# Router's logits ahead of the token transposes, and the first expert step's tokens from products instead of a gather

## The chip, the cores and the metric

The kernel runs on one core of one Trainium2 chip. The metric is the device time of one execution, in microseconds (us). The profile names the engines PE (TensorE matmul), PEld (TensorE weight load), DVE (VectorE), ACT (ScalarE), POOL (GpSimd) and SP (SyncE, which here only issues DMAs). TensorE's granted clock is given as a share of 2.4 GHz: 1.00 is 2.4 GHz, 0.50 is 1.2 GHz.

## The reference

Two decoder layers run for 256 prompt tokens and 8 sample tokens, 264 in all, with 1024 channels, in float32. What matters here is the end of the second layer: a cross-attention, then a top-2-of-8 expert block.

```python
x = x + rmsnorm(cross_attend(h, mem_k[l], mem_v[l], wq, wo), norm_x_post[l])
h = rmsnorm(x, norm_ffn_pre[l])
# moe_swiglu:
logits = h @ router                               # 264 x 8
top_v, top_i = lax.top_k(logits, 2)
w = softmax(top_v)
for e in range(8):                                # each expert: 1024 -> 3584 -> 1024
    out += gates[:, e] * ((silu(h @ wg[e]) * (h @ wu[e])) @ wd[e])
x = x + rmsnorm(out, norm_ffn_post[l])
```

## The kernel before

Every engine has its own program, written out by hand; semaphores order them. No scheduler moves anything: what stands first in an engine's block is issued first, and a waiting instruction holds up all that is behind it on that engine. Activations lie transposed (channels on partitions, 264 tokens along the free axis): `XT` is the residual stream and `HT` the normalised one, each in eight chunks of 128 channels.

**Weights in two parts.** A float32 weight is split into a rounded high part (ACT, `fp32r`) and the rest (DVE: weight minus high part). PE multiplies high by high, high by low and low by high. Both parts lie in `weight_parts` (`wr_`), a ring of four quarters of 128 x 1024.

**The expert loop** (L1404 on PE, L1820 on ACT, L2484 on DVE, L542 on SP) has eight steps here, one per expert, each for up to 128 tokens. A step takes 84 quarters; for each, ACT makes the high part (L1830), DVE the low part (L2509) and PE does six products (L1422 to L1424, L1431 to L1433). SP keeps seven 1 MB slots of raw weights filled (L552). It starts when `rounds_ready` is set, and loads a slot again when `lo_made` says that it is used up.

**Between the second attention and the loop** the work is small and mostly serial. ACT takes the root of the last norm (L1514), DVE inverts it (L1906) and scales the eight chunks (L1911, semaphore `normed`). PE turns the tokens to rows (L1353, tiles `htok`), ACT copies them out to `h_tok` (L1799), POOL writes them to HBM as `h_rows` (L735). PE computes the logits (L1359), DVE finds the top two (L2387 to L2396) and a mask (L2402), ACT takes the exponential for the gates (L1801), PE counts places (L1372, L1374, tile `posn`), and DVE makes a table of who goes where (L2415 to L2425, then `rounds_ready`). For step 0 DVE makes `pick`, a 0/1 matrix of tokens by places (L2442), computes the rows where each token's result will lie (L2464 to L2479), and copies out the indices that PE made from `pick` (`slots`, L1380; `slots_out`, L2456). POOL then gathers the picked rows from `h_rows` (L739), PE turns them back (L1386), ACT rounds them to `xe_hi` (L1807), and DVE makes `xe_lo` (L2450). Beside the gather, PE turns `XT` into rows (L1399) and ACT copies them to `x_tok` (L1816), which only the end of the kernel reads. Two products of zeros (L1364) clear banks 4 and 5 and set `quarter_used`, for which ACT's first high part waits.

**At the end of each attention** PE reads the sample tokens' cached values (L1219), DVE copies the result of the four heads from bank 7 into `o_tm` (L2227), and PE turns it (L1225).

## Time and profile before

| what | value |
|---|---|
| time, median of 3 runs | 2107.33 us (2101.82 to 2109.88) |
| the profiled execution's own time | 2101.9 us |
| its span in the trace | 2100.3 us |
| PE busy | 1978.5 us, 94% of the span |
| DVE busy | 1477.2 us, 70% |
| ACT busy | 1240.6 us, 59% |
| mean granted TensorE clock | 0.959 |
| chain that ended last | PE 86%, DVE 5%, DMA 3%, ACT 2% |

The page cuts the span into 40 slices of 52.5 us. In most of them PE is busy nine tenths or more. The slice from 1050 to 1103 us has 6 tenths of PE, and the DMA engines move 101 GB/s in it. There the second attention ends and the experts begin; from the next slice on the DMA engines move 363 to 389 GB/s until the last expert is loaded.

### The profile page before, as it was taken

To read this page: it belongs to the slowest core of one execution; us is meant where nothing else is said; L and a number is where in the kernel's file an instruction comes from. 1 tells how busy PE (TensorE), PEld (TensorE's weight loads), DVE (VectorE), ACT (ScalarE), POOL (GpSimd) and SP (SyncE) were. 2 spreads that over 40 slices of the span, in tenths; PEclk is the share of its full clock that TensorE was granted. 3 is DMA by queue.
4 is the path that set the end of the run, shared out by engine and by line. 5 is a ranking of instruction groups with operands and counts; after the bars stand their busy time and mean duration, and the time that the engine had idled before them with its cause. 6 is when DMAs were issued, how large, how long until landed. Compare 5 with 4: busy or idle time off the path is not lost.

```text
span 2100.3 us, 30112 instructions
## 1 busy us (share of the span) xinstructions
PE 1978.5 (94%) x10773; PEld 1629.8 (78%) x10773; DVE 1477.2 (70%) x2164; ACT 1240.6 (59%) x1681; POOL 127.6 (6%) x163
## 2 busy tenths in 40 slices
PE   7989999999999999879968999999999999999996
PEld 5774646967999998777657888888888888888874
DVE  2404536563765376466447999999999999999997
ACT  3331433533554464353337888878888887888875
POOL 2000101001000000220010000000000000000210
PEclk9999998989999999889888999999999999999998
DMA  6333666645655534865529999999999999999992
GB/s 153 127 112 120 201 220 230 245 172 175 222 181 171 171 121 157 261 234 231 181 98 379 377 373 385 363 389 367 383 375 373 377 374 380 372 386 371 373 389 101
DMA packets 236095, 560.25 MB, mean 267 GB/s; under 512 B 10662, under 2 KB 13954, under 8 KB 236006
## 3 DMA queue, kind: packets, MB, share of 16 engines
q1 hardware_dynamic: 213422, 474.87, 63.0%
q0 software_dynamic: 22592, 84.26, 11.9%
q8 instruction: 55, 0.90, 0.2%
q14 instruction: 26, 0.21, 0.0%
HBM read 529.57 MB, written 29.62 MB: 266 GB/s over the span
## 4 chain that ended last, share of the span: by engine, by line
PE 86%; DVE 5%; DMA 3%; issue 2%; ACT 2%; POOL 0%; ACTq 0%; DVEq 0%; POOLq 0%
PE banks L1431 9%; PE banks L1433 9%; PE banks L1432 9%; PE banks L815 6%; PE banks L890 5%; PE banks L1422 5%; PE banks L1424 5%; PE banks L1423 5%; PE banks L863 5%; PE banks L864 5%; PE banks L865 5%; PE banks L846 2%; PE banks L910 2%; PE banks L847 2%; PE banks L852 2%
## 5 line engine op out<-in xcount | busy, mean ns | idle before, releaser
L2509 DVE TENSOR_TENSOR weight_parts<-arena,weight_parts 128x1024 fp32r<-128x1024 f32 x672 | 805.2, 1230 | 63.7 <-ACT weight_parts L1830 33.0
L1830 ACT ACTIVATE weight_parts<-arena 128x1024 fp32r<-128x1024 f32 x672 | 701.0, 1061 | 145.9 <-PE banks L1433 92.5
L1431 PE MATMUL banks<-weight_parts,token_parts 128*128 128x512 f32 x896 | 356.4, 398 | 7.9 <-DVE weight_parts L2509 7.9
L1433 PE MATMUL banks<-weight_parts,token_parts 128*128 128x512 f32 x896 | 350.3, 391 | 0.0
L1432 PE MATMUL banks<-weight_parts,token_parts 128*128 128x512 f32 x896 | 349.6, 390 | 0.0
L1480 ACT ACTIVATE weight_parts<-arena 128x1024 fp32r<-128x1024 f32 (+1 forms) x158 | 161.0, 1035 | 197.2 <-PE banks L865 60.2
L1881 DVE TENSOR_TENSOR weight_parts<-arena,weight_parts 128x1024 fp32r<-128x1024 f32 (+1 forms) x158 | 184.1, 1193 | 112.6 <-ACT weight_parts L1480 112.1
L863 PE MATMUL banks<-token_parts,weight_parts 128*128 128x264 f32 x736 | 212.6, 289 | 6.3 <-DVE arena L1931 5.9
L864 PE MATMUL banks<-token_parts,weight_parts 128*128 128x264 f32 x736 | 211.0, 287 | 0.0
L865 PE MATMUL banks<-token_parts,weight_parts 128*128 128x264 f32 x736 | 211.0, 287 | 0.0
L1431 PEld LDWEIGHTS banks<-weight_parts,token_parts 128*128 128x128 f32 x896 | 168.8, 188 | 45.0 <-DVE weight_parts L2509 11.9
L1433 PEld LDWEIGHTS banks<-weight_parts,token_parts 128*128 128x128 f32 x896 | 168.6, 188 | 36.1
L1432 PEld LDWEIGHTS banks<-weight_parts,token_parts 128*128 128x128 f32 x896 | 169.0, 189 | 33.0
L1422 PE MATMUL banks<-weight_parts,token_parts 128*128 128x512 f32 x448 | 176.0, 393 | 2.0 <-DVE weight_parts L2509 2.0
L1424 PE MATMUL banks<-weight_parts,token_parts 128*128 128x512 f32 x448 | 174.4, 389 | 0.0
L1423 PE MATMUL banks<-weight_parts,token_parts 128*128 128x512 f32 x448 | 174.4, 389 | 0.0
L863 PEld LDWEIGHTS banks<-token_parts,weight_parts 128*128 128x128 f32 x736 | 140.8, 191 | 11.0 <-DVE arena L1931 6.3
L815 PE MATMUL banks<-arena 128*128 128x264 f32 (+1 forms) x592 | 136.3, 391 | 7.8 <-DVE arena L1911 4.4
L864 PEld LDWEIGHTS banks<-token_parts,weight_parts 128*128 128x128 f32 x736 | 140.5, 191 | 0.0
L865 PEld LDWEIGHTS banks<-token_parts,weight_parts 128*128 128x128 f32 x736 | 140.2, 190 | 0.0
L815 PEld LDWEIGHTS banks<-arena 128*128 128x128 f32 (+1 forms) x592 | 111.2, 189 | 33.2 <-issue 8.9
L890 PE MATMUL banks<-arena 128*128 128x512 f32 x256 | 112.3, 594 | 0.5 <-DMA arena<-in_xa_wk 0.5
(471 smaller groups left out, 2663.5 us busy)
## 6 DMA issues: line engine op xcount, KB each, us to landing
arena<-in_moe_w_gate SPq DMA_DIRECT2D x112, 1024.0 KB, 7.4
arena<-in_moe_w_up SPq DMA_DIRECT2D x112, 1024.0 KB, 7.6
arena<-in_moe_w_down SPq DMA_DIRECT2D x112, 1024.0 KB, 7.3
arena<-in_ev_w_in SPq DMA_DIRECT2D x18, 1024.0 KB, 5.1
arena<-in_cache_mem_k POOLq DMA_DIRECT2D x16, 1024.0 KB, 10.8
arena<-in_cache_mem_v POOLq DMA_DIRECT2D x16, 1024.0 KB, 7.3
arena<-in_od_w_in SPq DMA_DIRECT2D x16, 1024.0 KB, 5.6
arena<-in_ffn_w_gate SPq DMA_DIRECT2D x10, 1024.0 KB, 5.1
```

The lines of the kernel that those rows point to most:

```text
L815: last = mm(b[0:m, 0:T], w[:, k, i * P:i * P + m], rhs[:, k0 + k, :], start=(k0 + k == 0), stop=(k0 + k == kchunks - 1))
L863: mm(b[:, 0:T], hi[:, part], hi_x(c), start=(c == 0), stop=False)
L864: mm(b[:, 0:T], hi[:, part], lo_x(c), start=False, stop=False)
L865: last = mm(b[:, 0:T], lo[:, part], hi_x(c), start=False, stop=(c == chunks - 1))
L1422: mm(out, xh, hi[:, cols], start=(s == 0 and i == 0), stop=False)
L1423: mm(out, xh, lo[:, cols], start=False, stop=False)
L1424: last = mm(out, xl, hi[:, cols], start=False, stop=(s == NSL - 1 and i == 3))
L1431: mm(out, xh, hi[:, cols], start=(c == 0), stop=False)
L1432: mm(out, xh, lo[:, cols], start=False, stop=False)
L1433: last = mm(out, xl, hi[:, cols], start=False, stop=(c == DC - 1))
L1830: f(wr_[:, q % QRING, 0, :], quarter(q), ACT.Copy).then_inc(S("hi_made"), 1)
L2509: TT(wr_[:, q % QRING, 1, :], quarter(q), wr_[:, q % QRING, 0, :].bitcast(F32), ALU.subtract) \
```

## The change

Five edits, cut to their core in the diff below.

1. PE turns `XT` into rows (new tile name `xtok`) right after the last square sums, and ACT copies those to `x_tok` right after the root. Then come the logits, each waiting for one chunk of `HT` alone; the transposes of `HT` (`htok`) follow behind the logits.
2. ACT rounds the three token groups of `h_tok` to `h_hi` as soon as they are copied, ahead of the exponential. DVE makes a second `pick` in `fp32r` (`pick_part`), then `h_lo`. PE multiplies `h_hi` and `h_lo` by `pick_part`, 24 products each, into banks 2 to 5. That gives step 0 its tokens already turned, the high part in banks 2 and 3 and the low part in 4 and 5. POOL's first gather and the transposes behind it are gone. All of `h_hi`, `h_lo` and `pick_part` lie in the weight ring.
3. `slots()` stands behind the products. The two products of zeros stand behind `xe_ready`, since banks 4 and 5 now hold the low parts. DVE copies the indices out between the two halves of its row arithmetic, and `xe_lo` from the banks behind all of it.
4. ACT does a one-column Silu when `rounds_ready` comes.
5. In both attentions ACT copies heads 0 and 1 to `o_tm`, and DVE heads 2 and 3.

```diff
@@ PE, behind the second attention
-            wait_norm(10)
+            for g, (t0, nt) in enumerate(GROUPS):
+                for half in range(2):
+                    b = take(n_of("xtok", 2 * g + half))
+                    for c in range(4):
+                        last = tr(b[0:nt, c * P:(c + 1) * P], XT[:, 4 * half + c, t0:t0 + nt], ident)
+                    last.then_inc(tile_done, 1)
+            pe.wait_ge(S("router_loaded"), 32)
+            b = take(n_of("logit"))
+            for g, (t0, nt) in enumerate(GROUPS):
+                for k in range(DC):
+                    wait_norm(10, k + 1)
+                    last = mm(b[0:nt, 8 * g:8 * g + 8], HT[:, k, t0:t0 + nt], wr[:, k, :], start=(k == 0), stop=(k == DC - 1))
+            last.then_inc(tile_done, 1)
+
             pe.wait_ge(S("experts_may_start"), 1)
...
-            pe.wait_ge(S("experts_may_start"), 1)
-            for half in range(2):
-                last = mm(ps[:, 4 + half, :], oe[:, 0:P], oe[:, 0:512], start=True, stop=True)
-            last.then_inc(S("quarter_used"), QRING)
...
             pe.wait_ge(S("rounds_ready"), 1)
             pe.wait_ge(S("pick_ready"), 1)
-            slots()
...
-            pe.wait_ge(S("xe_loaded"), 16)
-            turn_tokens()
+            for part, made, first_bank in ((h_hi, S("x_hi_made"), 2), (h_lo, S("x_lo_made"), 4)):
+                pe.wait_ge(made, _made + 3)
+                for c in range(DC):
+                    for g, (t0, nt) in enumerate(GROUPS):
+                        last = mm(ps[:, first_bank + c // 4, (c % 4) * P:(c % 4 + 1) * P], part[0:nt, g, c * P:(c + 1) * P],
+                                  pick_part[0:nt, g, :], start=(g == 0), stop=(g == 2))
+            last.then_inc(S("xe_turned"), 1)
+            slots()
+            pe.wait_ge(S("xe_ready"), 1)
+            for half in range(2):
+                last = mm(ps[:, 4 + half, :], oe[:, 0:P], oe[:, 0:512], start=True, stop=True)
+            last.then_inc(S("quarter_used"), QRING)
@@ ACT, end of each attention
+                act.wait_ge(S("v_cache_used"), NB * (l + 1))
+                act.wait_ge(S("pts_zeroed"), l + 1)
+                for h in range(2):
+                    last = f(o_tm[32 * h:32 * h + NB, :], ps[32 * h:32 * h + NB, 7, 0:256], ACT.Copy)
+                last.then_inc(S("o_rows"), 1)
@@ ACT, ahead of the loop
+            act.wait_ge(empty["a"], emptied(n_of("htok", 5))[1])
+            for g, (t0, nt) in enumerate(GROUPS):
+                f(h_hi[0:nt, g, :], h_tok[0:nt, g, :], ACT.Copy).then_inc(S("x_hi_made"), 1)
             act.wait_ge(S("top_diff"), 1)
...
+            f(sg[0][:, 0:1], eps_c, ACT.Silu)
             act.wait_ge(S("xe_turned"), 1)
@@ DVE, ahead of the loop
+                if parted:
+                    for g in range(3):
+                        TS(pick_part[:, g, :], iota, cur[:, g:g + 1], cur[:, 3 + g:4 + g], ALU.is_equal, ALU.mult)
...
-            picks(0, 1)
+            picks(0, 1, True)
+            for g, (t0, nt) in enumerate(GROUPS):
+                dve.wait_ge(S("x_hi_made"), _made + g + 1)
+                TT(h_lo[0:nt, g, :], h_tok[0:nt, g, :], h_hi[0:nt, g, :].bitcast(F32), ALU.subtract).then_inc(S("x_lo_made"), 1)
...
-            tokens_lo(0)
+            dve.wait_ge(S("xe_turned"), 1)
+            v.tensor_copy(xe_lo[:, 0:512], ps[:, 4, :])
+            dve.wait_ge(S("xe_hi_made"), 2)
+            v.tensor_copy(xe_lo[:, 512:D], ps[:, 5, :]).then_inc(S("xe_ready"), 1)
@@ POOL
-            pool.wait_ge(S("slots_ready"), 1)
-            gather_tokens()
```

The diff numbers its new lines by the changed kernel, so most lines of it stand a little further down than before (the rounding in the loop is L1830 before and L1844 after, the subtraction L2509 and L2531).

PE's order before, from the last transposes of `HT` (L1353) over the logits (L1359) and the products of zeros (L1364) to the count of places (L1372, L1374) and the step's indices (L1380):

```order
L1353 MATMUL banks<-arena 8x128 [waits tile_emptied_by_act]
L1353 MATMUL banks<-arena 8x128 x3
L1359 MATMUL banks<-arena 128x8 [waits tile_emptied_by_act,router_loaded]
L1359 MATMUL banks<-arena 128x8 x15
L1359 MATMUL banks<-arena 8x8 x8
L1364 MATMUL banks<-arena 128x512 [waits experts_may_start]
L1364 MATMUL banks<-arena 128x512
L1372 MATMUL banks<-arena 128x8 [waits tile_emptied_by_act,mask_ready]
L1372 MATMUL banks<-arena 128x8 x5
L1374 MATMUL banks<-arena 128x8 x3
L1380 MATMUL banks<-arena 128x2 [waits pick_ready,rounds_ready]
```

PE's order after, from the last transposes of `HT` (L1367, which now stand behind the logits) over the count of places (L1375, L1377), the 48 products of tokens and picks (L1400) and the indices (L1383) to the products of zeros (L1406):

```order
L1367 MATMUL banks<-arena 8x128 [waits tile_emptied_by_act]
L1367 MATMUL banks<-arena 8x128 x3
L1375 MATMUL banks<-arena 128x8 [waits tile_emptied_by_act,mask_ready]
L1375 MATMUL banks<-arena 128x8 x5
L1377 MATMUL banks<-arena 128x8 x3
L1400 MATMUL banks<-weight_parts 128x128 [waits tile_emptied_by_dve,tile_emptied_by_act,x_hi_made,pick_ready,rounds_ready]
L1400 MATMUL banks<-weight_parts 128x128 x23
L1400 MATMUL banks<-weight_parts 128x128 [waits x_lo_made]
L1400 MATMUL banks<-weight_parts 128x128 x23
L1383 MATMUL banks<-arena 128x2 x3
L1406 MATMUL banks<-arena 128x512 [waits xe_ready]
L1406 MATMUL banks<-arena 128x512
```

The logits have moved from behind the transposes of `HT` to ahead of them, the 48 products stand between the count and the indices, and the products of zeros have moved from ahead of the count to the very end, behind `xe_ready`.

ACT's order before, from the copies of `h_tok` (L1799) over the exponential (L1801), the copies of `x_tok` (L1816) and the rounding of the step's tokens (L1807) to the first weights of the loop (L1830):

```order
L1799 ACTIVATE arena<-banks 128x512 [waits tile_done] x3
L1799 ACTIVATE arena<-banks 8x512 [waits tile_done] x2
L1801 ACT_TABLE_LOAD
L1801 ACTIVATE arena<-arena 128x3 [waits top_diff]
L1816 ACTIVATE arena<-banks 128x512 [waits x_tok_done,rounds_ready]
L1816 ACTIVATE arena<-banks 128x512 [waits x_tok_done] x3
L1816 ACTIVATE arena<-banks 8x512 [waits x_tok_done] x2
L1807 ACTIVATE token_parts<-banks 128x512 [waits xe_turned]
L1807 ACTIVATE token_parts<-banks 128x512
```

ACT's order after, from the same copies (L1813) over the rounding of the tokens (L1816), the exponential (L1818) and the one-column Silu (L1830) to the rounding of the step's tokens (L1824):

```order
L1813 ACTIVATE arena<-banks 128x512 [waits tile_done] x3
L1813 ACTIVATE arena<-banks 8x512 [waits tile_done] x2
L1816 ACTIVATE weight_parts<-arena 128x1024 [waits tile_emptied_by_act]
L1816 ACTIVATE weight_parts<-arena 128x1024
L1816 ACTIVATE weight_parts<-arena 8x1024
L1818 ACT_TABLE_LOAD
L1818 ACTIVATE arena<-arena 128x3 [waits top_diff]
L1830 ACT_TABLE_LOAD
L1830 ACTIVATE arena<-arena 128x1 [waits rounds_ready]
L1824 ACTIVATE token_parts<-banks 128x512 [waits xe_turned]
L1824 ACTIVATE token_parts<-banks 128x512
```

Three roundings now stand between the copies and the exponential's table load. The table loads that the loop's body had, one at its first rounding and one at its first Silu, are gone from it; one stands ahead of the loop.

DVE's order after, from the two kinds of picks (L2455, L2458) over `h_lo` (L2478), the first half of the row arithmetic (L2483, L2485) and the indices (L2472, L2473) to its second half (L2488 to L2500) and `xe_lo` (L2502, L2504):

```order
L2458 TENSOR_SCALAR arena<-arena 128x128 x3
L2478 TENSOR_TENSOR weight_parts<-arena,weight_parts 128x1024 [waits x_hi_made] x2
L2478 TENSOR_TENSOR weight_parts<-arena,weight_parts 8x1024 [waits x_hi_made]
L2483 TENSOR_TENSOR arena<-arena 128x8 x6
L2485 TENSOR_REDUCE arena<-arena 128x6 [waits dve_step]
L2472 COPY arena<-banks 128x1 [waits slots_done,dve_step]
L2473 CAST arena<-banks 128x1
L2487 COPY arena<-banks 128x1
L2488 TENSOR_SCALAR arena<-arena 128x6
```

Before, L2464 to L2479 stood in one piece behind the picks and the copies of the indices came after them; now the indices, and with them the wait for PE's `slots`, stand in the middle.

## Rows read from the trace of the kernel before

**Rows 1.** Windows, one expert: us, busy time (instructions) of PE, PEld, DVE, ACT, POOL, clock, DMA share, GB/s.

```profile
1231.00:1350.00 119.00, 118.80 (x544) 98.21 (x543) 110.46 (x108) 98.07 (x104) 1.68 (x2) 1.00 1.02 376
```

**Rows 2.** Waits of SP's queue, 1112 to 2070 us: us in total, times, longest.

```profile
SPq L552 <- DVE weight_parts L2509: 754.3, 329, 8.7
```

**Rows 3.** The chain that ended last, 1075 to 1113 us: start us, us, what.

```profile
1075.61 4.24 PE banks L1353 x24
1079.85 3.97 PE banks L1359 x48
...
1087.06 0.19 DVE arena L2402
...
1097.37 7.67 DMA arena<-h_rows,arena
1105.09 1.98 PE banks L1386 x8
...
1111.86 0.80 PE banks L1431
1112.66 0.43 PE banks L1432
```

**Rows 4.** One line, L2227: duration ns min/median/max, first and last start us.

```profile
L2227 DVE COPY arena<-banks x8: 411/420/431, 491.3 to 1031.2; 8x256 f32<-8x256 f32 x8
```

**Rows 5.** Timeline of ACT, 1023 to 1037 us: start, us, instruction [idle before, releaser].

```profile
1023.18 1.05 ACT L1480 ACTIVATE weight_parts<-arena 128x1024 fp32r<-128x1024 f32 x1
1035.99 1.06 ACT L1480 ACTIVATE weight_parts<-arena 128x1024 fp32r<-128x1024 f32 x1 [11.77 <-PE banks L852]
```

**Rows 6.** Groups by line and shape, ACT, 1120 to 2070 us: count, busy us, mean ns.

```profile
L1830 ACT ACT_TABLE_LOAD x7 | 9.0, 1283 | 0.1
```

**Rows 7.** Timeline of PE at the start of the second expert.

```profile
1238.64 0.39 PE L1433 MATMUL banks<-weight_parts,token_parts 128*128 128x512 f32 x1
1239.24 0.50 PE L1431 MATMUL banks<-weight_parts,token_parts 128*128 128x512 f32 x1 [0.20 <-DVE weight_parts L2509]
```

**Rows 8.** Timeline of all engines, 1072 to 1113 us.

```profile
1072.22 3.33 DVE L1911 SCALAR_TENSOR_TENSOR arena<-arena 128x264 f32<-128x264 f32 x8
...
1078.46 2.09 ACT L1799 ACTIVATE arena<-banks 128x512 f32<-128x512 f32 x4 [0.26 <-PE banks L1353]
...
1083.73 1.98 PE L1364 MATMUL banks<-arena 128*128 128x512 f32 x4
...
1088.30 0.50 DVE L2411 SCALAR_TENSOR_TENSOR arena<-arena 128x8 f32<-128x8 f32 x3
...
1090.47 0.18 DVE L2415 COPY arena<-banks 128x24 f32<-128x24 f32 x1 [1.67 <-PE banks L1374]
...
1091.75 0.14 DVE L2425 CAST arena<-arena 128x1 int32<-128x1 f32 x1
...
1092.85 0.85 DVE L2442 TENSOR_SCALAR arena<-arena 128x128 f32<-128x128 f32 x3
...
1093.85 1.50 PE L1380 MATMUL banks<-arena 128*128 128x2 f32 x6 [3.49 <-DVE arena L2442]
...
1094.46 0.17 DVE L2467 TENSOR_SCALAR arena<-arena 128x6 f32<-128x6 f32 x1
...
1096.21 0.17 DVE L2479 CAST arena<-arena 128x6 uint32<-128x6 f32 x1
...
1108.20 1.28 ACT L1830 ACT_TABLE_LOAD   x1
1109.49 2.95 ACT L1830 ACTIVATE weight_parts<-arena 128x1024 fp32r<-128x1024 f32 x3
1110.58 3.49 DVE L2509 TENSOR_TENSOR weight_parts<-arena,weight_parts 128x1024 fp32r<-128x1024 f32 x3 [1.57 <-ACT weight_parts L1830]
```

**Rows 9.** Two windows in which PE did only transposes (L1353): columns as in rows 1.

```profile
1076.00:1077.00 1.00, 1.00 (x7) 1.00 (x6) 0.00 (x0) 0.18 (x1) 0.00 (x0) 0.50 0.00 0
1078.60:1079.50 0.90, 0.90 (x11) 0.74 (x10) 0.00 (x0) 0.90 (x2) 0.00 (x0) 1.00 0.00 0
```

More of the change, by code:

```diff
@@ L254, in program @@
         pick = split(at(ME + 10240, 384), 3)
+        flat_parts = wr_[:, :, :, :].rearrange("p q k n -> p (q k n)")
+        h_hi, h_lo = (split(flat_parts[:, i * 3072:(i + 1) * 3072], 3) for i in range(2))
+        pick_part = split(flat_parts[:, 6144:6528], 3)
         gb = at(ME + 10624, D)
@@ L340, in program @@
                 plan("out1", 8)
-        plan("htok", 6), plan("logit", 1, "v"), plan("posn", 1, "v")
+        plan("xtok", 6), plan("logit", 1, "v"), plan("htok", 6), plan("posn", 1, "v")
         def n_of(name, i=0):
@@ L1354, in _ @@
                     last.then_inc(tile_done, 1)
-            pe.wait_ge(S("router_loaded"), 32)
-            b = take(n_of("logit"))
-            for g, (t0, nt) in enumerate(GROUPS):
-                for k in range(DC):
-                    last = mm(b[0:nt, 8 * g:8 * g + 8], HT[:, k, t0:t0 + nt], wr[:, k, :], start=(k == 0), stop=(k == DC - 1))
-            last.then_inc(tile_done, 1)
-            pe.wait_ge(S("experts_may_start"), 1)
-            for half in range(2):
-                last = mm(ps[:, 4 + half, :], oe[:, 0:P], oe[:, 0:512], start=True, stop=True)
-            last.then_inc(S("quarter_used"), QRING)
             pe.wait_ge(S("mask_ready"), 1)
@@ L1390, in _ @@
             pe.wait_ge(S("pick_ready"), 1)
-            slots()
             pe.wait_ge(empty["a"], emptied(n_of("htok", 5))[1])
             pe.wait_ge(empty["v"], emptied(n_of("posn"))[1])
-            for g, (t0, nt) in enumerate(GROUPS):
-                for half in range(2):
-                    if g:
-                        pe.wait_ge(S("x_tok_ready"), 2 * g + half - 1)
-                    for c in range(4):
-                        last = tr(ps[0:nt, half, c * P:(c + 1) * P], XT[:, 4 * half + c, t0:t0 + nt], ident)
-                    last.then_inc(S("x_tok_done"), 1)
-            pe.wait_ge(S("xe_loaded"), 16)
-            turn_tokens()
+            for part, made, first_bank in ((h_hi, S("x_hi_made"), 2), (h_lo, S("x_lo_made"), 4)):
[10 more added lines that the diff above has]
+            last.then_inc(S("quarter_used"), QRING)
             steps_v = nc.values_load(steps_i[0:1, 0:1], engines=[mybir.EngineType.PE], min_val=NE, max_val=3 * NE)
@@ L1792, in _ @@
             attention(1, 7, 8)
+            copies("xtok", [x_tok[0:GROUPS[i // 2][1], i // 2, (i % 2) * 512:(i % 2 + 1) * 512] for i in range(4)])
+            for i in (4, 5):
+                b = tile(n_of("xtok", i))
+                f(x_tok[0:NB, 2, (i % 2) * 512:(i % 2 + 1) * 512], b[0:NB, :], ACT.Copy).then_inc(empty["a"], 1)
             act.wait_ge(S("experts_may_start"), 1)
@@ L1811, in copy_oe @@
                 f(oe[:, 512:D], ps[:, 5, :], ACT.Copy).then_inc(S("oe_copied"), 1)
-            for g, (t0, nt) in enumerate(GROUPS):
-                for half in range(2):
-                    act.wait_ge(S("x_tok_done"), 2 * g + half + 1)
-                    f(x_tok[0:nt, g, half * 512:(half + 1) * 512], ps[0:nt, half, :], ACT.Copy).then_inc(S("x_tok_ready"), 1)
+            f(sg[0][:, 0:1], eps_c, ACT.Silu)
             act.wait_ge(S("xe_turned"), 1)
@@ L2225, in attention @@
                 dve.wait_ge(S("v_cache_used"), NB * (l + 1))
-                for h in range(XH):
+                for h in range(2, XH):
                     last = v.tensor_copy(o_tm[32 * h:32 * h + NB, :], ps[32 * h:32 * h + NB, 7, 0:256])
@@ L2434, in _, with picks @@
             dve.wait_ge(S("experts_may_start"), 1)
-            def picks(step, count):
+            def picks(step, count, parted=False):
                 v.tensor_copy(cur.unsqueeze(1), table[:, bass.ds(step, 1), :]).then_inc(S("cur_ready"), 1)
                 dve.wait_ge(S("cur_ready"), count)
+                if parted:
+                    for g in range(3):
+                        TS(pick_part[:, g, :], iota, cur[:, g:g + 1], cur[:, 3 + g:4 + g], ALU.is_equal, ALU.mult)
                 v.tensor_copy(tok_gate[:, :, 1], cur[:, 6:9])
@@ L2466, in _ @@
             link(v.tensor_reduce(place, place_x.rearrange("p (k e) -> p k e", k=6), X, ALU.add))
+            slots_out(1)
+            v.tensor_copy(gate_slot, ps[:, 7, 1:2])
             TS(place_r[:, 0:6], place, float(P) - 0.5, float((NE - 1) * P), ALU.is_gt, ALU.mult)
```

11 lines of the change are left out of this document (4 added, 7 removed).

## The prediction

> **What bounds the kernel now.** I read the page's slices first, then the windows of one expert, then the chain that ended last between the attention and the first expert, and last the timelines of ACT and DVE there. In a window of one expert PE is busy 118.80 of 119 us at the full clock, DVE 110 and ACT 98 [rows 1]. SP's queue waited 754 us for DVE to free a slot [rows 2], so the weights come as fast as they are used up. PE is the bound in the loop, and what moves the first product of the loop moves the end by the same amount. Before the loop the chain runs through one engine after the other: transposes 4.24 us, logits 3.97, DVE's top-two arithmetic, a gather whose wait alone is 7.67, transposes of the gathered rows 1.98, then a rounding and a subtraction, and the first product of an expert at 1111.86 [rows 3]. That last time is what the change has to move. I call it T0 and work in the clock of the trace of before.
>
> The sums are made against the profiled run: 2101.9 us, of which the span is 2100.3 and 1.6 lies around it. The median of the runs shown, 2107.33, is 5.4 above that; differences are added to the median.
>
> **The attentions' copies.** DVE copies four heads at 0.42 us each, once per layer [rows 4], and PE's next transpose waits for them. ACT now does two beside DVE's two. That leaves 0.84 of 1.68 on the path, if ACT is as quick; by its 0.52 us for 512 columns (2.09 over four, rows 8) its two would take 1.04. I take 0.84 per layer, so -1.7 in all, at worst -1.3. ACT stood idle 11.8 us there [rows 5]. Behind ACT's new wait stands the rounding of one weight quarter, done at 1023.18 before, and behind that DVE's subtraction. It comes about 8 us later. PE doesn't give the first of the four quarters back before 1035.9, since ACT's next rounding waits for that [rows 5], and it needs the late one only after it; that costs nothing.
>
> **The loop.** A table load of 1.28 us stands at the loop's top, seven times in the rows behind the first expert [rows 6], and one more at the first Silu. Both leave the loop's body. At the second expert PE's products start 0.60 us apart instead of 0.22 (half of the 0.43 at 1.2 GHz, rows 3), waiting for DVE, which is behind ACT [rows 7]. If the load is the cause, 0.38 goes at seven boundaries, -2.7 in all; if DVE's picks alone make that gap, 0. DVE is 92% busy, so 1.28 us more of slack on ACT should close it; I take -2.7.
>
> **The logits.** The last chunk is scaled at 1072.22 + 3.33 = 1075.55 [rows 8], and the logits used to end at 1083.82 [rows 3]. Now `x_tok`'s transposes fill PE's wait for DVE's scaling; without that cover they would cost what the 24 of `HT` took, 4.24. Behind the last chunk 34 of the 48 logit instructions are left (the last of group one, two groups of eight, two instructions each). At 3.97/48 = 0.083 that is 2.8 us and an end at 1078.4; at half the clock 5.6 and 1081.2. PE is nearly idle just before, so I take the middle, 1079.8: 4.0 earlier.
>
> **The wait that replaces them.** ACT now stands behind the logits. `HT`'s transposes follow them, and ACT's six copies ended 4.9 us after the first transpose started before (1075.61 to 1080.55, rows 3 and 8). With a faster clock 3.7 is the least; I take 4.4, so 1084.2. Three roundings follow, 2.95 by the loop's three of the same size [rows 8] and 0.1 for the wait: 1087.2. Only then comes the table load for the exponential, 1.28, and the exponential, 0.25 with its hand-offs: 1088.8. Before, that load was done while the logits ran. DVE waits for it with the whole gate arithmetic. That takes 1.55 (mask done 1087.25, last step 1088.80, rows 3 and 8), and from the table to `rounds_ready` 1.42 (1090.47 to 1091.89). So `rounds_ready` comes at 1091.8, against 1091.89: the gain of the logits is given back whole. SP's loads hang on the same semaphore and don't move either. The count of places on PE stays hidden behind ACT.
>
> What a table load costs is read from the first rounding: it starts at 1109.49, 0.01 after the load's end at 1109.48 [rows 8], so 1.28 is all. The Trainium skill, ScalarE: Activation LUTs, section What ACT_TABLE_LOAD costs, adds a drain of about 1.38 us to each switch of tables; by an estimate from it `rounds_ready` would come 1.4 us later than I say. The row shows no such wait, so it is not in the sum.
>
> **The tokens of step 0.** The picks were ready at 1093.70, 1.81 behind `rounds_ready`; three more of the same kind (0.85, rows 8) make it 1094.5. DVE's three subtractions take 3.49 [rows 8]: 1098.0. Beside them PE does 24 products with 128 moving columns in `fp32r`, of which the trace has none. From below the nearest row is the transposes of the same shape, 8 in 1.98 at 1.2 GHz with one drain in it [rows 3], about 0.22 each, half of that at 2.4; from above a product of 512 columns, 0.43 at 1.2 GHz. I take the transposes' price, since load and stream have the same size. High parts: 24 x 0.22 = 5.3, to 1099.8. Low parts, half at each clock: 24 x 0.165 = 4.0, to 1103.8. Before, the tokens were turned at 1107.07. So 3.3 us are won here, out of gather and transposes of nearly 10.
>
> **The tail.** Before, T0 was 4.8 us behind the turned tokens. Now: `slots` 0.75 to 1.5 (1.50 cold, rows 8), 1.0; three tiny copies 0.25; the second half of DVE's row arithmetic 1.92 (1094.46 to 1096.38); two copies to `xe_lo`, 1024 columns, 1.2 by a subtraction of that size; the products of zeros, 1.98 at the full clock and nearly twice that at half, 2.8; then ACT's rounding and DVE's subtraction, 2.37 (1109.49 to 1111.86). That is 9.5, where table load and hand-offs cost 4.8 before. The row arithmetic and the products of zeros were off this stretch before; now they stand in it. T0 = 1113.4, +1.5.
>
> **Sum:** -1.7 - 2.7 + 1.5 = -2.9. That makes 2099.0 for the profiled run and 2104.4 for the median. Steady experts, the last expert and the end are unchanged.
>
> **Rivals.**
> *The small work is as quick as it can be.* All logits at 2.4 GHz (1078.4), copies 3.7, products 0.125 each, zeros 1.98: `rounds_ready` at 1089.7, picks 1092.3, low parts from 1095.8 to 1098.8, T0 = 1107.3, -4.6. With the other terms -9.0: 2098.3. For it speaks that PE has more to do in this stretch than before; against it that several idle stretches of PE remain.
> *The products cost as much as 512 columns.* Then 24 x 0.43 = 10.3 for the high parts, to 1104.8, and 24 x 0.32 = 7.7 for the low, to 1112.5; T0 = 1122.1, +10.2, in all +5.8: 2113.1, slower than before. It decides from about 0.25 us a product on (48 products of 0.19 and the 2.9 won), where the sum crosses zero. For it speaks that no `fp32r` product in the trace has fewer than 264 columns; against it that load and transposes at 128 columns show no such price.
> *Transposes don't raise PE's clock.* Then the logits (1081.2) and all behind them run at 1.2 GHz, the copies take 4.9, `rounds_ready` is 1.9 later: 2106.3. Against it: the granted clock is 0.50 in one window and 1.00 in another 2.6 us on, while PE did nothing but transposes [rows 9]. The Trainium skill, TensorE: Matmul & The Clock Gate, Part 4, says that the full clock does not engage for transposes; the trace shows otherwise.
> *The gather's removal is worth what it waited.* 7.67 less with the logits' 4.0 would be over 11. It would need ACT's exponential to come early, and the order puts it behind three roundings.
>
> **How the numbers follow.** Chances: forecast 0.55, quick work 0.20, dear products 0.13, cold clock 0.07, anything else 0.05. A measurement of this kernel can tell about 0.5% from no change: 10.5 us, so faster ends at 2096.8 and slower begins at 2117.9. The runs shown spread over 8 us, so I give each case some 4 us to both sides. Faster: 0.08 of the forecast, nearly half of the quick case, a third of the rest, 0.15. Slower: a fifth of the dear products, a little of the rest, 0.05. Within: 0.80. The range goes from 2095, three below the quick case, to 2113, the dear one.
>
> **What would show it.** In the profile of the changed kernel: the exponential's table load starting right behind the third rounding, with DVE idle before the gate arithmetic (right), or the load done ahead of the logits' end (wrong); `rounds_ready` and SP's first load of experts within 2 us of before; products of 128 columns 0.1 to 0.25 us apart (right), or more (wrong); the first product of the loop 8 to 11 us behind the last low part; no table load and no gap of 0.6 at the experts' boundaries; 0.84 us less between the cached values and the transpose in either attention. A time under 2097 or over 2113 would make the prediction wrong.

## The result and the profile after

The changed kernel takes 2115.33 us (median of 9 runs, 2111.74 to 2122.07) against 2107.33 of the kernel before on the same chip (9 runs, 2098.73 to 2111.98). The ratio is 1.0050, with a 95% interval of 1.0033 to 1.0066: 7 to 14 us slower. The forecast of 2104.4 is 10.9 us too low, and the time lies above the range.

The profiled execution took 2119.4 us, of which the span is 2117.7. The two traces can't be laid over each other by their clocks: the root of the last norm, from which ACT goes on to the logits, starts here:

```profile
1069.88 0.48 ACT L1514 ACTIVATE arena<-banks,arena 128x264 f32<-128x264 f32 x1 [1.08 <-PE banks L910]
```

in the profile before, and at 1076.32 in the one after. The 6.4 us between them are not the change's: the copies of the first attention started 8.6 us later already (491.3 in [rows 4], 499.9 below), and nothing ahead of them was changed. In the profiles of the experiments this root lies anywhere from 1063.2 to 1074.0. So all stage times below count from the root of their own trace. The loop's first product, T0, was at 41.98 from it ([rows 3], 1111.86) and is now at 53.96.

The chain that ended last in the changed kernel, from the root to the loop (start us, us, what):

```profile
1076.32 0.48 ACT arena L1519
...
1079.31 0.70 PE banks L1359 x4
...
1082.04 4.50 PE banks L1359 x34
1086.54 5.33 PE banks L1367 x24
1091.89 0.59 ACT arena L1813
1092.51 2.95 ACT weight_parts L1816 x3
1095.47 1.28 ACT L1818
...
1102.80 16.36 PE banks L1400 x48
1119.16 1.47 PE banks L1383 x6
...
1123.51 0.54 DVE token_parts L2504
1124.09 3.80 PE banks L1406 x4
1127.91 1.06 ACT weight_parts L1844
1129.00 1.24 DVE weight_parts L2531
1130.28 0.80 PE banks L1436
```

It answers to [rows 3] step by step. The logits end at 10.2 from the root, where they ended at 13.9. `HT`'s transposes took 4.24 and now take 5.33. The gather and its 7.67 are gone; in their place stand 48 products in 16.36, 0.34 us each. The table load for the exponential (L1818, 1.28) stands behind the three roundings (L1816), as the prediction had it. What that cost DVE stands in its timeline (in brackets: idle before, and what ended it), with the row arithmetic that now waits for `slots`:

```profile
1097.01 0.17 DVE L2417 TENSOR_SCALAR arena<-arena 128x3 f32<-128x3 f32 x1 [7.03 <-ACT arena L1818]
...
1099.97 0.14 DVE L2438 CAST arena<-arena 128x1 int32<-128x1 f32 x1
...
1120.94 0.16 DVE L2488 TENSOR_SCALAR arena<-arena 128x6 f32<-128x6 f32 x1
```

DVE stood idle for 7.03 us, and `rounds_ready` came at 23.8 from the root against 22.0 before (the end of L2438 here, of L2425 in [rows 8]).

Windows of the changed kernel (columns as in [rows 1]; the clock is the number ahead of the last two):

```profile
1079.30:1081.90 2.60, 2.52 (x14) 2.02 (x14) 2.60 (x7) 0.42 (x1) 0.00 (x0) 1.00 0.03 6
1081.90:1086.50 4.60, 4.58 (x37) 4.44 (x36) 0.09 (x1) 0.00 (x0) 0.00 (x0) 0.50 0.00 0
1086.50:1091.80 5.30, 5.30 (x28) 4.64 (x26) 3.03 (x22) 2.97 (x5) 0.00 (x0) 0.50 0.00 0
...
1091.80:1094.20 2.40, 2.40 (x19) 2.28 (x17) 0.00 (x0) 2.28 (x3) 1.24 (x2) 0.93 0.06 26
...
1107.80:1112.80 5.00, 5.00 (x16) 3.88 (x15) 0.00 (x0) 0.00 (x0) 0.00 (x0) 0.50 1.05 389
1112.80:1119.10 6.30, 6.30 (x20) 4.77 (x20) 0.00 (x0) 0.00 (x0) 0.00 (x0) 0.50 1.05 386
...
1119.20:1120.60 1.40, 1.40 (x6) 1.31 (x6) 0.00 (x0) 1.08 (x2) 0.00 (x0) 0.50 1.07 395
1124.10:1127.80 3.70, 3.70 (x4) 1.17 (x4) 0.00 (x0) 0.00 (x0) 0.00 (x0) 0.50 0.00 0
...
1248.00:1367.00 119.00, 118.79 (x544) 98.24 (x543) 110.34 (x109) 96.05 (x102) 1.60 (x2) 1.00 1.02 377
```

The first logits run at 2.4 GHz, the other logits and all transposes of `HT` at 1.2. The count of places right behind the transposes runs almost wholly at 2.4 again (0.93 in the window from 1091.80). In the products PE is busy in every part of the windows, and the clock still stays at 0.50 to their end, and so in `slots` (1119.20) and in the products of zeros (1124.10). The last window is an expert, the same as [rows 1].

Three more answers: the attentions' copies (one line each: ns min/median/max, first and last start), PE's transpose behind them in the kernel before and in the changed one, and the second expert's first product.

```profile
L2241 DVE COPY arena<-banks x4: 422/426/429, 499.9 to 1037.1; 8x256 f32<-8x256 f32 x4
```

```profile
L1720 ACT ACTIVATE arena<-banks x4: 373/374/374, 499.9 to 1037.1; 8x256 f32<-8x256 f32 x4
```

```profile
1031.73 0.44 PE L1225 MATMUL banks<-arena 128*128 128x128 f32 x2 [1.84 <-DVE arena L2227]
```

```profile
1037.60 0.44 PE L1226 MATMUL banks<-arena 128*128 128x128 f32 x2 [0.99 <-DVE arena L2241]
...
1256.29 0.39 PE L1438 MATMUL banks<-weight_parts,token_parts 128*128 128x512 f32 x1
1256.89 0.50 PE L1436 MATMUL banks<-weight_parts,token_parts 128*128 128x512 f32 x1 [0.21 <-DVE weight_parts L2531]
```

DVE copies two heads in place of four [rows 4], ACT's two are a little quicker, and PE's transpose waits 0.99 us where it waited 1.84. The gap of 0.60 at the second expert stands as in [rows 7], although no table load is left in the loop.

The account: T0 +12.0; from T0 to the end 987.4 us against 988.4, -1.0; attentions -1.7 (twice 0.85). Sum +9.3, and the runs show +8 by their medians, +7 to +14 by the ratio.

### The profile page after: what moved, and what is told of

Read it like the earlier page. It is cut to its first block, busy times and chain, and to the rows that moved or that the text cites. A ratio compares the mean times of both kernels' runs of the same rounds, so it can differ in the third digit from the quotient of the medians.

```text
span 2117.7 us, 30187 instructions
## 1 busy us (share of the span) xinstructions
PE 2002.3 (95%) x10813; PEld 1646.2 (78%) x10813; DVE 1481.8 (70%) x2166; ACT 1230.2 (58%) x1674; POOL 126.9 (6%) x162
## 4 chain that ended last, share of the span: by engine, by line
PE 86%; DVE 5%; DMA 3%; ACT 2%; issue 2%; POOL 0%; DVEq 0%; ACTq 0%; POOLq 0%
PE banks L1436 9%; PE banks L1438 9%; PE banks L1437 9%; PE banks L816 6%; PE banks L891 5%; PE banks L864 5%; PE banks L1429 5%; PE banks L1427 5%; PE banks L1428 5%; PE banks L865 5%; PE banks L866 5%; PE banks L911 2%; PE banks L847 2%; PE banks L848 2%; PE banks L853 2%
## 5 line engine op out<-in xcount | busy, mean ns | idle before, releaser
L2531 DVE TENSOR_TENSOR weight_parts<-arena,weight_parts 128x1024 fp32r<-128x1024 f32 x672 | 806.3, 1232 | 64.5 <-ACT weight_parts L1844 30.9
L1844 ACT ACTIVATE weight_parts<-arena 128x1024 fp32r<-128x1024 f32 x672 | 704.5, 1062 | 165.1 <-PE banks L1438 98.6
L1436 PEld LDWEIGHTS banks<-weight_parts,token_parts 128*128 128x128 f32 x896 | 168.7, 188 | 43.5 <-DVE weight_parts L2531 10.5
## 6 DMA issues: line engine op xcount, KB each, us to landing
arena<-in_cache_mem_k POOLq DMA_DIRECT2D x16, 1024.0 KB, 10.9
```

Of the source, the lines that this page charges most:

```text
L1436: mm(out, xh, hi[:, cols], start=(c == 0), stop=False)
L1844: f(wr_[:, q % QRING, 0, :], quarter(q), ACT.Copy).then_inc(S("hi_made"), 1)
L2531: TT(wr_[:, q % QRING, 1, :], quarter(q), wr_[:, q % QRING, 0, :].bitcast(F32), ALU.subtract) \
```

## The experiments

The theory after the result: 48 products take 16.36 us because the chip can't hide a weight load here and because the clock doesn't rise; ACT's order gives back the logits' gain. Rivals were a price by columns, and a clock lost only by PE's wait ahead of the products. Each kernel ran on the chip beside the kernel before; "changed" is the kernel of the change.

**Are the products dear by their columns?** Three of four chunks move 256 columns in place of 128 (the second half lies in the next chunk's place, which is then written over).

```
-                        last = mm(..., pick_part[0:nt, g, :], ...)
+                        wide = 1 if c % 4 == 3 else 2
+                        last = mm(..., pick_part[0:nt, g, 0:wide * P], ..., skip_group_check=True)
```

> The changed kernel with one thing altered: in three of four chunks the product of tokens and picks streams 256 columns (the pick and 128 zeros) instead of 128. Theory A (a product of 128 columns is streamed at several clock cycles a column): 256 columns cost either the same or less than the 0.34 us at 1.2 GHz that 128 cost, because the price of the narrow form is its own, about 0.21 to 0.25 us. Theory B (columns times a fixed number of cycles, 3.2 of them at 128): 0.68 us. Theory C (the price is the load of the stationary operand, whatever streams): 0.34 us in both forms. Time from the root of the last norm to the first product of the loop: A about 50 us, B 66, C 54 (54.0 in the changed kernel, 42.0 before).

Measured: 2116.89 us; 48 products in 18.92 us, T0 at 56.2. Twice the columns in 36 products cost 2.56 us, 0.07 each, where 128 columns at 1.2 GHz take 0.107. None of the three forecasts came: 56.2 lies nearest to no change, but the columns are not free, nor is the price in proportion to them. What the load does is seen in PE's loads (PEld) of that kernel:

```profile
1097.54 0.50 PEld L1401 LDWEIGHTS banks<-weight_parts 128*128 128x128 f32 x2 [8.65 <-issue]
1098.27 0.28 PEld L1401 LDWEIGHTS banks<-weight_parts 8*128 8x128 f32 x1 [0.22 <-issue]
1098.78 0.50 PEld L1401 LDWEIGHTS banks<-weight_parts 128*128 128x128 f32 x2 [0.22 <-issue]
1099.50 0.28 PEld L1401 LDWEIGHTS banks<-weight_parts 8*128 8x128 f32 x1 [0.23 <-issue]
```

The two loads of 128 rows follow each other without a gap. Before and behind each load of 8 rows (the last group's) there is a gap of 0.22, about as long as the 256 columns that stream then (0.213). That points to the change of the number of rows.

**Does ACT's order hold the start?** The exponential stands ahead of the three roundings.

```
+            act.wait_ge(S("top_diff"), 1)
+            f(tw[:, :, 1], tw[:, :, 0], ACT.Exp).then_inc(S("top_exp"), 1)
             act.wait_ge(empty["a"], emptied(n_of("htok", 5))[1])
             for g, (t0, nt) in enumerate(GROUPS):
                 f(h_hi[0:nt, g, :], h_tok[0:nt, g, :], ACT.Copy)...
-            act.wait_ge(S("top_diff"), 1)
-            f(tw[:, :, 1], tw[:, :, 0], ACT.Exp).then_inc(S("top_exp"), 1)
```

> The changed kernel with ACT's exponential ahead of the three roundings of the tokens. If the table load behind the roundings holds up the gate arithmetic, DVE's 7.0 us of waiting for the exponential goes and rounds_ready comes 4 to 5 us earlier behind the logits' end (13.5 us in the changed kernel, 8.1 before); the count of places on PE is then what DVE waits for. If the count alone were the bound, rounds_ready would move by less than 1 us. The first product of the loop comes earlier by the same 4 to 5 us.

Measured: 2111.58 us; `rounds_ready` 2.97 earlier, T0 at 50.98, 2.98 earlier. ACT's timeline there:

```profile
1086.20 1.28 ACT L1815 ACT_TABLE_LOAD   x1
1087.49 0.21 ACT L1815 ACTIVATE arena<-arena 128x3 f32<-128x3 f32 x1
1087.61 2.93 ACT L1818 ACTIVATE weight_parts<-arena 128x1024 fp32r<-128x1024 f32 x3
```

The gain is the three roundings' 2.95 and no more, since the load now stands where they stood.

**Is it PE's wait that costs the clock?** 24 products without use, 512 columns each, keep PE at work ahead of the picks.

```
+            for i in range(24):
+                mm(ps[:, 6, :], xr_[:, 0:P], xr_[:, 0:512], start=True, stop=True)
             pe.wait_ge(S("rounds_ready"), 1)
```

> The changed kernel with 24 idle products of 512 columns on PE (their result is not used) while it waits for the picks. Theory A (the products of tokens and picks are dear because they run at 1.2 GHz): they start at 2.4 GHz, cost 0.17 us each while that lasts and 8 us in all instead of 16.4. Theory B (a stream of these products doesn't hold the clock): the first ones cost 0.17, then the granted clock falls to 1.2 GHz while PE works without a break, and the sum is 11 to 15 us.

Measured: 2111.6 us; products 14.39 in place of 16.36, T0 at 52.0. Windows of the products:

```profile
1096.70:1099.00 2.30, 2.30 (x12) 1.80 (x12) 2.30 (x3) 0.00 (x0) 0.00 (x0) 1.00 0.82 289
1099.00:1103.00 4.00, 4.00 (x14) 3.06 (x15) 1.65 (x8) 0.00 (x0) 0.00 (x0) 0.58 1.05 396
1103.00:1111.00 8.00, 8.00 (x25) 6.11 (x25) 0.00 (x0) 0.00 (x0) 0.00 (x0) 0.50 1.05 388
```

They start at 2.4 GHz and fall to 1.2 among themselves, with PE busy all the time. The wait ahead is not the cause; 2 us is all that a warm start gives.

**Is the rounded form dear?** Plain float32 products, without high and low parts by rows, and without the three roundings and three subtractions.

```
-            for part, made, first_bank in ((h_hi, S("x_hi_made"), 2), (h_lo, S("x_lo_made"), 4)):
-                pe.wait_ge(made, _made + 3)
+            for c in range(DC):
+                for g, (t0, nt) in enumerate(GROUPS):
+                    last = mm(ps[:, 2 + c // 4, ...], h_tok[0:nt, g, c * P:(c + 1) * P], pick[0:nt, g, :], ...)
```

> The changed kernel, but the step's tokens come from one set of 24 plain float32 products of h_tok and pick, and high and low parts are made of the result as before the change; no roundings ahead of the exponential, no h_lo, the products of zeros early again. If the form of the product is what costs, 24 float32 products (two instructions each) take about 48 x 0.21 = 10 us at 1.2 GHz, against 16.4 for 48 of the other form, rounds_ready comes 4 us earlier, and the tail behind the tokens falls from 11.1 to about 4 us: from the root to the loop about 36 us, 6 less than before the change. If float32 products of 128 columns cost 0.34 or more per instruction, the products take 16 us or more and the stretch is 42 us.

Measured: 2105.13 us against 2103.97 of the one run of before beside it. 24 products show as 48 instructions and take 15.03 us, 0.31 each; T0 at 41.68, 5.7 later than hoped. So the rounded form is not what makes them dear. But without the products of zeros and the row arithmetic in its tail the stretch is as long as with the gather.

**Rows or sums?** First the loops exchanged, so that all eight chunks of a group follow each other; then the chunks as they were, with only the 8-row products put at the end.

```
-                for c in range(DC):
-                    for g, (t0, nt) in enumerate(GROUPS):
+                for g, (t0, nt) in enumerate(GROUPS):
+                    for c in range(DC):
...
-                                  pick_part[0:nt, g, :], start=(g == 0), stop=(g == 2))
+                                  pick_part[0:nt, g, :], start=(g == 0 and c % 4 == 0), stop=(g == 2), skip_group_check=True)
```

> The changed kernel with the loops of the 48 products exchanged: all eight chunks of group one, then of group two, then the eight products with 8 rows of the last group, for the high and then for the low parts; before, every third product had 8 rows. Times from the last norm's root, as the changed kernel has them: products 26.5 to 42.8 (48 x 0.34), loop's first product (T0) 54.0. Theory A (a weight load runs ahead of the product before it only when both have the same number of rows, so the 8-row products between the others keep every load in the open): the 32 products with 128 rows come to 0.22 apart or less, the whole to 10.5 to 12.5 us, T0 48 to 50. Theory B (with 128 columns the load is in the open whatever its neighbours are): 0.34 each as before, 16.4 us, T0 54. Theory C (the 8-row products alone are dear): the 32 products take what they took, the 16 fewer or more.

```
-                for c in range(DC):
-                    for g, (t0, nt) in enumerate(GROUPS):
+                for c, g in [(c, g) for c in range(DC) for g in (0, 1)] + [(c, 2) for c in range(DC)]:
...
+                              pick_part[0:nt, g, :], start=(g == 0 and c % 4 == 0), stop=(g == 2), skip_group_check=True)
```

> The changed kernel with its loops left as they are for the two groups of 128 rows (chunk by chunk, two products one after the other into the same sum), and the eight products with 8 rows moved behind them, for the high and for the low parts. It separates two readings of e5, which changed both the sequence of row numbers and the sequence of sums. Theory A (the change of the number of rows keeps the load in the open): 0.23 each, 11 us as in e5, T0 48.6 from the root. Theory B (a product that adds to the sum of the product just before it waits for it): every second of the 32 products is held as in the changed kernel, 0.34 on the mean or more, 14 to 16 us, T0 51.5 to 54.

Measured: 2110.7 and 2101.7 us, one run each, so only the stages are compared. In both the 48 products take 11.04 us and T0 is at 48.65: 5.3 us less. A timeline row of the second kernel and a window of its products, to be read against 1107.80:1112.80 above:

```profile
1089.66 11.04 PE L1400 MATMUL banks<-weight_parts 128*128 128x128 f32 x48 [8.60 <-DVE arena L2458]
```

```profile
1094.00:1098.00 4.00, 4.00 (x20) 3.88 (x19) 0.00 (x0) 0.00 (x0) 0.00 (x0) 0.50 1.05 390
```

The loads now fill 3.88 of 4.00 us beside the products; they filled 3.88 of 5.00. The second kernel still has two products one after the other into the same sum, so it is not the sums: a load waits for the product before it when the number of rows changes, and hides beside it when it doesn't. The starts of single products say the same. In the changed kernel they repeat every 1.02 us: 0.27 from 128 rows to 128, 0.35 from 128 to 8, 0.40 from 8 to 128. In the second kernel they are 0.21 apart between equal rows, of 128 or of 8, 0.33 to 0.35 at its three changes, and 0.28 right behind them.

Both orders also set `start`, which begins a sum, once in each bank and no longer at each chunk. That is not the cause: in the second kernel the fifth chunk begins with `start` and follows at 0.21 like the chunks without it, and in the changed kernel the 0.35 stand ahead of the products with 8 rows, which never had it.

The Trainium skill, TensorE: Matmul & The Clock Gate, Part 3 (The mechanism), says that a load overlaps with a running product only where the two lie in different groups of rows, and names beside that a load into a background buffer as one that is pulled ahead. These runs show loads hidden between products on the same 128 rows, which the first half excludes and the second allows, and open where 8 rows follow 128; here the measurement decides.

**Do the two mends add up?** The changed kernel with the exponential first and the groups outer (both edits as above).

> The changed kernel with e2 and e5 together: the exponential ahead of the three roundings, the products group by group; all else is as the change has it (48 rounded products, products of zeros and row arithmetic behind them). If the two add up (3.0 and 5.3), T0 lies at 45.7 from the root against 41.98 before, and the total at before +3.7 -1.0 -1.7 = 1 us above it, ratio 1.0005, within what can be told. If the earlier start finds the low parts late, up to 2 us more: ratio 1.0015.

Measured: 2106.60 us, ratio 0.9997 (0.9980 to 1.0015). T0 at 45.63: 2.97 and 5.3 add up to the tenth.

```profile
1092.75 11.04 PE L1400 MATMUL banks<-weight_parts 128*128 128x128 f32 x48 [5.64 <-DVE arena L2458]
...
1108.72 3.74 PE L1406 MATMUL banks<-arena 128*128 128x512 f32 x4 [3.47 <-DVE token_parts L2504]
```

The loss is gone, and no gain is left, because the tail with its products of zeros stands.

**Tokens moving.** Picks as weights, tokens as 512 moving columns, then copies and eight transposes as before; exponential first, products of zeros ahead.

```
-                for c in range(DC):
-                    ... part[0:nt, g, c * P:(c + 1) * P], pick_part[0:nt, g, :] ...
+                    for g, (t0, nt) in enumerate(GROUPS):
+                        last = mm(ps[:, half, :], pick_part[0:nt, g, :], part[0:nt, g, half * 512:(half + 1) * 512], ...)
```

> The changed kernel with the exponential ahead of the three roundings and with the operands exchanged: the picks are the weights and the tokens move, 512 columns at a time, so 12 products in place of 48 (3 groups, 2 halves, high and low parts into one sum). The result lies by rows, so two copies of 512 columns on ACT and the eight transposes of the kernel before follow, and the products of zeros go back ahead of the stretch. Theory A (a product costs its columns at 1.2 GHz, 0.43, the load hidden): 12 in 5.2 us plus a wait for the low parts; products 23.5 to 31.5, copies to 32.5, transposes to 34.5, T0 39 to 40 from the root (kernel before 41.98, changed 53.96), total 4 to 5 us under the kernel before. Theory B (every load in the open, 0.23 more each): 2.8 us later, T0 42, total 1 to 2 under the kernel before.

Measured: 2099.21 us, ratio 0.9958 (0.9942 to 0.9974). Products:

```profile
1094.31 1.91 PE L1405 MATMUL banks<-weight_parts 128*128 128x512 f32 x3 [3.67 <-DVE arena L2465]
1097.66 5.69 PE L1405 MATMUL banks<-weight_parts 128*128 128x512 f32 x9 [1.44 <-DVE weight_parts L2485]
```

12 products in 7.60 us, 0.63 each, 0.2 over their columns' 0.43, so theory B's price, and 8 rows stand between 128 here too; but T0 came at 39.47, by theory A's. I had the stretch behind the transposes (end at 35.9) too long.

**The small parts alone.** The kernel before with ACT's two copies per attention, as in the change, and the Silu ahead of the loop.

```
+            f(sg[0][:, 0:1], eps_c, ACT.Silu)
             act.wait_ge(S("xe_turned"), 1)
```

> The kernel before with two parts of the change alone: ACT copies two of the attentions' four heads, and a Silu stands ahead of the loop so that its table is loaded there once. Theory A (the prediction): 0.84 us less in each of two attentions; the load of 1.28 that stood in the loop's path is gone from T0, 42.0 to 40.7; and the gaps of 0.6 at seven experts' boundaries close, 2.7 less: 5 to 6 us in all, ratio 0.9973. Theory B (from the changed kernel's trace, where the gap of 0.60 at the second expert still stands without any load): the boundaries give nothing, because DVE's own work makes the gap; 1.7 and 0.8 to 1.3 are left, 2.5 to 3 us, ratio 0.9987.

Measured: 2103.17 us, ratio 0.9975 (0.9961 to 0.9989). The second expert begins as before:

```profile
1235.13 0.39 PE L1433 MATMUL banks<-weight_parts,token_parts 128*128 128x512 f32 x1
1235.73 0.50 PE L1431 MATMUL banks<-weight_parts,token_parts 128*128 128x512 f32 x1 [0.21 <-DVE weight_parts L2515]
```

From T0 to the end it takes 988.6 us (before 988.4). So the boundaries give nothing. From the turned tokens to T0 it is 3.56 in place of 4.80: the first load's 1.28 was worth 1.24 there. In this execution the logits ended 1.2 later from the root than before, so T0 moved by 0.4 only. The ratio is larger than these parts' sum.

**The gather kept.** As above, with the logits first, and the exponential's table loaded ahead of ACT's six copies.

```
+            f(sg[0][:, 0:1], eps_c, ACT.Exp)
             for i in range(6):
...
+                if i == 2:
+                    act.wait_ge(S("top_diff"), 1)
+                    f(tw[:, :, 1], tw[:, :, 0], ACT.Exp).then_inc(S("top_exp"), 1)
```

> The kernel before with the attentions' copies shared, the Silu ahead of the loop, the logits ahead of the tokens' transposes and the gather kept; the exponential's table is loaded ahead of ACT's six copies of tokens and the exponential itself stands behind the third of them. No products of picks with tokens. Theory A: the logits end at 10.2 from the root in place of 13.9, the count of places at 17.9 in place of 20.5, rounds_ready 19.4 to 20.0 in place of 21.9, the gather is as long as before, T0 38 to 39 in place of 42.0; with 1.7 from the attentions 5 to 6 us under the kernel before, ratio 0.9973. Theory B (the gather is held by its queue and not by the slots): T0 stays within 1 us of 42, ratio 0.999.

Measured: 2098.23 us, ratio 0.9954 (0.9938 to 0.9971); `rounds_ready` at 21.2 and T0 at 39.85, both a little later than expected: the products of zeros (1.96 us) stand ahead of the count of places, for which DVE then waits 4.19 us.

**The best version.** e4's float32 products, group by group, with the exponential early.

```
-            for c in range(DC):
-                for g, (t0, nt) in enumerate(GROUPS):
+            for g, (t0, nt) in enumerate(GROUPS):
+                for c in range(DC):
...
+                              pick[0:nt, g, :], start=(g == 0 and c % 4 == 0), stop=(g == 2), skip_group_check=True)
```

> The kernel of e4 (24 products of picks with tokens in plain float32, which the trace shows as 48 instructions; no high and low parts of tokens by rows, no roundings on ACT; rounding and subtraction of the turned result as before the change) with the two mends that the runs before point to: all eight chunks of a group follow each other, so that the number of rows changes twice and not 16 times, and the exponential's table is loaded ahead of ACT's six copies, with the exponential behind the third. Times from the last norm's root. Theory A (the load hides behind a neighbour of equal rows, for float32 as it did in e5 for rounded parts, 0.23 each): rounds_ready 19.4 to 19.8 (e4 20.7), products 21.5 to 32.6 in place of 22.7 to 37.8, T0 36 to 37 against 41.98 before and 39.5 in e6; with the attentions' 1.7 and the loop's 1.0 some 7 to 8 us under the kernel before, ratio 0.996 to 0.9965. Theory B (float32 instructions come in pairs of their own, whose price doesn't depend on neighbours): 0.31 each, T0 40 to 40.7, ratio 0.998.

Measured: 2090.99 us, ratio 0.9917 (0.9897 to 0.9937), so 0.8% under the kernel before, and under the changed one, which lies above that. T0 at 32.91, over 3 us earlier than expected. Two timeline rows and three windows of the products:

```profile
1095.34 8.01 PE L1402 MATMUL banks<-arena 128*128 128x128 f32 x48 [1.04 <-issue]
...
1106.92 0.79 PE L1434 MATMUL banks<-weight_parts,token_parts 128*128 128x512 f32 x1 [2.72 <-DVE weight_parts L2522]
```

```profile
1097.30:1099.30 2.00, 2.00 (x11) 2.00 (x11) 0.56 (x3) 0.00 (x0) 0.00 (x0) 0.50 0.93 339
1099.30:1101.30 2.00, 2.00 (x16) 1.88 (x14) 0.00 (x0) 0.00 (x0) 0.00 (x0) 0.82 1.05 401
1101.30:1103.30 2.00, 2.00 (x18) 1.88 (x17) 0.00 (x0) 0.00 (x0) 0.00 (x0) 1.00 1.05 395
```

Here the clock rises among the products, which makes them 8.01 us and not 11. By stages the gain is 9.1 at T0, 0.6 behind it and 1.7 in the attentions, 11.4; the ratio says 13 to 22. In the four other kernels that were timed in several rounds (both mends, tokens moving, the small parts, the gather kept) the ratio is also 2 to 5 us better than the sum of the stages. What this rest is stays open.

## Why the prediction was wrong

T0 was put at +1.5 and came at +12.0. The difference of 10.5 splits into three. The largest part, the products, is enough by itself to turn the forecast of -2.9 into +4.2; the two others and the loop would have made it +2.3 without the products.

**The products: +7.1, the step that failed.** "I take the transposes' price, since load and stream have the same size": 5.3 + 4.0 = 9.3 us; they took 16.36. The price itself holds where it was taken from: with equal rows one product takes 0.23 at 1.2 GHz (11.04/48). What I left out is that every third product has 8 rows; that keeps the loads at every change of rows in the open, two in three, and costs 5.3 (16.36 - 11.04, shown twice). The rest, 1.7, is for the most part "half at each clock" for the low parts (24 x 0.065): the clock never rose. The rival "dear products" had the right sign, and its deciding point of 0.25 us a product was passed with 0.34. But its mechanism, a price as of 512 columns, is not what happened.

**`rounds_ready`: +1.9.** "The gain of the logits is given back whole" was right in kind: load and exponential stood behind the roundings. But from 1081.90 to the end of the transposes PE ran at 1.2 GHz: the transposes took 5.33 and not less than before, and ACT's copies ended at 16.2 from the root, not at 14.3. This is the price that the rival "transposes don't raise PE's clock" gave (1.9), on top of the forecast, but by another split, so that the equal sum is luck: the rival put 1.4 on the logits and 0.5 on the copies, and the trace has 0.3 (logits end at 10.2 for 9.9) and 1.5 (copies end 5.9 behind the logits for 4.4). [Rows 9] was one execution of another sequence. The Trainium skill, TensorE: Matmul & The Clock Gate, Part 4, says that transposes don't engage the full clock. The window 1086.50:1091.80 agrees, in rows 9 transposes ran at 1.00, and the window 1091.80:1094.20 shows the clock rise right behind 5.3 us of transposes; so these traces don't settle it.

**The tail: +1.6.** 9.5 was put from the last low part to T0, it took 11.1: the products of zeros 3.80 for 2.8, `slots` 1.47 for 1.0. Both ran at 1.2 GHz to their end.

**The loop: -1.0 for -2.7.** The condition under which the prediction gave 0 held: the gap at the boundary is DVE's, not the table load's. The 1.0 came mostly inside the first expert (126.6 us from T0 to the second expert against 127.4), and most of it is the clock. Windows from T0 on, of the kernel before, of the changed kernel and of the small parts alone:

```profile
1111.90:1116.00 4.10, 4.10 (x10) 3.27 (x11) 3.75 (x6) 3.52 (x5) 0.59 (x1) 0.50 1.05 386
```

```profile
1130.30:1133.10 2.80, 2.80 (x7) 2.23 (x8) 2.49 (x3) 2.47 (x4) 0.56 (x1) 0.50 0.16 26
```

```profile
1108.10:1113.00 4.90, 4.90 (x12) 3.85 (x13) 4.71 (x9) 3.40 (x5) 0.59 (x1) 0.50 1.06 389
```

Behind each of them the clock is 1.00. A product of 512 columns starts every 0.43 us at 1.2 GHz and every 0.22 in an expert at 2.4 (119 us for 544, [rows 1]). So by an estimate from these rows some 0.7 of the 1.0 is the slow stretch that ended earlier. The small parts alone, with no table load in the loop either but the longest slow stretch, took 988.6. What the loads' removal is worth behind T0 comes to 0.2 to 0.3 us; why the clock rose at these times no run shows.

**The attentions: right.** 0.85 per layer for 0.84; the delayed rounding cost nothing that the trace shows.

**The gather.** That its removal isn't worth what it waited was right. With the gather kept, the same small edits gave 0.9954.

## What to carry to other kernels

Before small products replace a transfer, look at the sequence of their stationary tiles: a tile with another number of rows between full ones puts its own load and the next one in the open (on the mean 0.34 us a product instead of 0.23), and it is mended by putting the odd ones at the end. When one edit brings a step forward, see what the next engine has in its queue ahead of the step that should profit, and move that load or rounding too. Price a short stretch of mixed work ahead of a steady loop at the lower granted clock, unless a trace of that very sequence shows the higher one.

## What the hardware showed that I had not expected

- A weight load hides beside the product before it between products with the same number of rows, and stays in the open where 8 rows follow 128 or 128 follow 8: from product to product 0.21 us against 0.35 and 0.40, for 128 columns at 1.2 GHz. The same 48 products took 11.04 us with the 8-row ones at the end and 16.36 with them between the others.
- Unbroken work of PE does not settle its clock. Rounded products stayed at 0.50 for 16.36 us, and for 11.04 us with equal rows together, and behind a busy PE they fell from 1.00 to 0.50 among themselves. Float32 products, group by group, rose to 1.00 after some 4 us; with the 8-row products among them they took 15.03 and stayed at 0.50. PE had been idle for 1.04 us ahead of the float32 products that rose, and for 5.6 to 8.6 us ahead of the grouped rounded ones. Which property decides, no run here separates.
- A float32 product of 128 columns shows as two instructions. With equal rows they start 0.21 us apart at 1.2 GHz, as rounded products do, so a float32 product costs as much as a high and a low part. That 24 of them took 8.01 us where 48 rounded ones took 11.04 is the clock.
